# Weight tiles split one tile earlier in steps that aren't projections

**Trace summary.** The page is one execution under the profiler, slowest core; times in us unless marked ns, Lnnn a source line. Parts: engine busy times, 40 slices in busy tenths (PEclk is TensorE's granted clock), DMA queues, the critical chain, the costliest instruction groups (busy, mean ns, idle before and its releaser), DMA issues. The chain is left out here.

```text
span 1465.5 us, 22121 instructions
## 1 busy us (share of the span) xinstructions
PE 1267.6 (86%) x8336; PEld 1110.2 (76%) x8336; DVE 810.8 (55%) x1600; ACT 586.8 (40%) x1045; POOL 52.7 (4%) x57
## 2 busy tenths in 40 slices
PE   5989998988876998999999989997667998796896
PEld 5989897888865988888888878893334777685586
DVE  4755554569666755565664444427775522654653
ACT  4854346351211343433333345534343223353442
POOL 0000000002121000000000000000000000010000
PEclk9999999998987999999999989997887999588998
DMA  6454443432311442478846613320000221031030
GB/s 238 147 173 130 158 145 107 152 116 73 101 58 64 152 162 88 158 292 287 315 164 257 238 58 100 102 87 1 1 1 14 72 86 59 29 96 49 1 101 30
DMA packets 46809, 170.80 MB, mean 117 GB/s; under 512 B 5200, under 2 KB 5840, under 8 KB 46064
## 3 DMA queue, kind: packets, MB, share of 16 engines
q1 hardware_dynamic: 46080, 165.58, 33.5%
q0 software_dynamic: 624, 3.80, 0.8%
HBM read 168.31 MB, written 1.05 MB: 116 GB/s over the span
## 5 line engine op out<-in xcount | busy, mean ns | idle before, releaser
L1360 DVE TENSOR_TENSOR w_lo<-w_raw,w_hi 128x1024 fp32r<-128x1024 f32 (+1 forms) x264 | 318.5, 1213 | 221.8 <-ACT w_hi L1184 189.4
L1184 ACT CAST w_hi<-w_raw 128x1024 fp32r<-128x1024 f32 (+1 forms) x264 | 267.4, 1036 | 122.7 <-PE lin L978 90.0
L976 PE MATMUL lin<-XH,w_hi 128*128 128x256 f32 x448 | 132.0, 295 | 3.1 <-DVE w_lo L1360 3.1
L977 PE MATMUL lin<-XL,w_hi 128*128 128x256 f32 x448 | 129.9, 290 | 0.0
L978 PE MATMUL lin<-XH,w_lo 128*128 128x256 f32 x448 | 129.7, 290 | 0.0
L1032 PEld LDWEIGHTS sum_bank<-ones,sqr 128*128 128x128 f32 x528 | 81.0, 228 | 63.4 <-ACT sqr L1213 62.2
L1032 PE MATMUL sum_bank<-ones,sqr 128*128 128x2 f32 x528 | 80.7, 270 | 52.8 <-ACT sqr L1213 51.4
L976 PE MATMUL lin<-NH,w_hi 128*128 128x256 f32 x416 | 121.5, 292 | 0.0
L977 PE MATMUL lin<-NL,w_hi 128*128 128x256 f32 x416 | 119.0, 286 | 0.0
L978 PE MATMUL lin<-NH,w_lo 128*128 128x256 f32 x416 | 118.9, 286 | 0.0
L976 PEld LDWEIGHTS lin<-XH,w_hi 128*128 128x128 f32 x448 | 88.9, 198 | 6.2 <-issue 6.1
(11 more groups left out here) (325 smaller groups left out, 3105.2 us busy)
## 6 DMA issues: line engine op xcount, KB each, us to landing
w_raw<-in_ada SPq DMA_DIRECT2D x48, 512.0 KB, 5.7
w_raw<-in_w_out SPq DMA_DIRECT2D x24, 512.0 KB, 3.4
w_raw<-in_gate SPq DMA_DIRECT2D x22, 512.0 KB, 6.1
w_raw<-in_up SPq DMA_DIRECT2D x22, 512.0 KB, 3.8
w_raw<-in_ffn_out SPq DMA_DIRECT2D x16, 512.0 KB, 3.8
w_raw<-in_q SPq DMA_DIRECT2D x16, 512.0 KB, 4.0
w_raw<-in_z SPq DMA_DIRECT2D x16, 512.0 KB, 3.3
w_raw<-in_k SPq DMA_DIRECT2D x10, 512.0 KB, 3.4
```

What stands on the lines that cost most here:

```text
L976: nc.tensor.matmul(bank[:, 0:W], wh, moving(H, kk), start=first, stop=False)
L977: nc.tensor.matmul(bank[:, 0:W], wh, moving(L, kk), start=False, stop=False)
L1184: scal.copy(w_hi[:, i % HL, 0:n], raw[:, tile["i"] % RAW, 0:n]).then_inc(w_hi_ready, 1)
L1360: vec.tensor_sub(w_lo[:, i % HL, 0:n], raw[:, tile["i"] % RAW, 0:n], w_hi[:, i % HL, 0:n].bitcast(F32)).then_inc(w_lo_ready, 1)
```

**Timings so far.**

- median of three runs: 1466.19 us (1460.62 to 1467.33)
- the profiled execution's own time: 1467.33 us
- its span: 1465.5 us
- PE busy: 1267.6 us, 86%
- DVE busy: 810.8 us, 55%
- ACT busy: 586.8 us, 40%
- DMA packets moved: 170.80 MB, mean 117 GB/s
- granted TensorE clock, mean: 0.918

**Reference program.**

```python
def first_block(...):
    xn = rmsnorm(h, norm_mix_g[l])
    q_a, k_a, v_a, q_b, f_b, i_b, og_b, g_a, g_b = split_cols(xn @ w_in[l])
    y_a = moba_attention(q_a, k_a, v_a, positions) @ w_br_attn[l]
    y_b = hgrn2(q_b, f_b, i_b, og_b, lb_all[l], hgrn_norm_g[l]) @ w_br_hgrn[l]
    merged = jax.nn.sigmoid(g_a) * y_a + jax.nn.sigmoid(g_b) * y_b
    h = h + merged @ w_out[l]
    h = h + memory_cross_attention(rmsnorm(h, norm_x_g[l]), rmsnorm(mem, norm_mem_g[l]),
                                   wq_x[l], wkv_x[l], wo_x[l])
    hn = rmsnorm(h, norm_ffn_g[l])
    gu = hn @ w_ffn_in[l]
    h = h + (jax.nn.silu(gu[..., :FFN_HIDDEN]) * gu[..., FFN_HIDDEN:]) @ w_ffn_out[l]
    return rmsnorm(h, final_norm_g)

def second_block(...):
    for i in range(DEPTH_2):
        shift, scale, gate = adaln(c, ada_w[i], ada_b[i])
...
        h = rms_norm(x, pre_g[i]) * (1.0 + scale) + shift
        hc = rms_norm(xc, pre_g[i]) * (1.0 + cscale) + cshift
...
        x = x + gate * rms_norm(y, post_g[i])
```

**Patch.** In both walks of the step list, ScalarE's and VectorE's, a step that isn't a projection now calls `split` with a limit that is one tile higher. `pos` is the number of tiles that the projections so far have taken, `LOOK` is 3. Before a step of another kind, tiles up to `pos + 2` (exclusive) were prepared, which the last projection had already asked for; now it is up to `pos + 3`. The limit ahead of a projection stays as it was.

```diff
@@ -1328,7 +1328,7 @@ (ScalarE)
                         pos += tile["kind"] == "split"
                         stream = tile["i"] + 1
                 else:
-                    split(pos + LOOK - 1, stream)
+                    split(pos + LOOK, stream)
                     if kind == "adamm":
                         stream = s["stream"]
                 if kind in do:
```

**Forecast.** TensorE was taken to set the projections' pace, with slack in weight preparation. The terms 1.4 + 3 + 2 + 4 - 5 gave about 5 us slower: 1471 us, range 1459 to 1486.

**Outcome.** Slower: a run takes 2.4% more time than it did.

The changed kernel takes 1497.93 us in the median (1496.53 to 1500.08) against 1462.99 us for the kernel before measured beside it: a ratio of 1.0236, with a 95% interval of 1.0220 to 1.0251. It is about 35 us slower; the forecast was 5 us slower, from 1466 to 1471 us. The profiled execution has a span of 1499.7 us, 34.2 us more than before.

The account below looks back on a forecast made before the run.

Parts of the forecast that it names:

- a third tile's cast ahead of the first gains: At the start: the third tile must land and be cast before ScalarE's gains, about 1.4 us lost.
- an attention's start: After the last V copy: a cast and a subtraction stand ahead of the exponentials, some 1.2 to 2 us, twice.
- residual work and norms: Ahead of the residual work and after two norms: another 2 us lost together.
- TensorE's waits for prepared weights: TensorE's waits for w_lo in two groups, 5.5 and 3.9 us: about 5 us expected back.
- 4 us over four pairs: Recurrence beside the memory's V: the split reuses a buffer the pair still reads, VectorE waits for its end; 4 us lost.
- a later wait hides most of it: Recurrence: qk starts 5 us later, but the later wait of 4.49 us hides most of that.
- The rival explanation: Rival in the cast-ahead-of-copy run: the 1.2 us subtraction ahead of VectorE's other work costs, near 1497 us; no chance given.

Follow-up runs that it names:

- ScalarE's half alone: The changed kernel with VectorE's limit put back as before the change, ScalarE's one tile higher, against the kernel before: 1464.36 us, ratio 1.000.

**Why the prediction was wrong.**

**The outcome and its main cause.** The kernel became 35 us slower, 1497.9 us against 1463.0 us, where 5 us slower was forecast. The cause is on VectorE: with the higher limit it meets a subtraction ahead of its norm, recurrence and attention work, and this subtraction waits for a cast on ScalarE that comes late. With VectorE's limit put back alone the kernel took 1464.4 us, as fast as before. With VectorE's order kept as in the change and ScalarE alone making its cast ahead of its copy of a projection, it took 1481.3 us; so about half of the loss is the lateness of casts, with every subtraction where the change puts it. With the old limit beside the recurrence's V pairs on top, it took 1468.4 us: repairing both kinds of late casts brought 30 of the 35 us back. In the first attention the subtraction in front costs by itself; with it also taken out of the front there the kernel took 1458.1 us. The repairs bring back more than the loss because they leave a gain of the change in place, told below, so 30 us is not an exact share.

**The direction was right, and the small terms were partly right.** The forecast gave 1.4 us for a third tile's cast ahead of the first gains; the gains started 1.74 us later (13.71 instead of 11.97 us). It gave 1.2 to 2 us for an attention's start, where a cast now stands ahead of the exponentials; at the differential attention the distance from the last V copy to the first exponential grew from 2.78 us (987.18 to 989.96) to 3.66 us (1014.17 to 1017.83), 0.9 us. It gave 2 us for residual work and norms; the stretch from the recurrence to the last FFN input tile, in which much of that work lies, became 6.9 us shorter, so no run shows this term. It gave 5 us back from TensorE's waits for prepared weights, and of these 9.4 us only 2.5 us came back.

**The failed step: an added split was priced by its own duration.** The forecast took 1.04 us for a cast and 1.22 us for a subtraction, and named a wait only where the buffer of a pair is still in use. It did not follow the subtraction back to the cast, and the cast back to what stands ahead of it in ScalarE's program. At the first projections that is the copy of the projection, which waits for TensorE's end. VectorE idled 12.84 us there (5.89 us before), TensorE 8.58 us behind it (2.0 us before), and the granted TensorE clock was 0.84 instead of 0.91 from 20 to 40 us. The forecast had 1.4 us for all of the start. The first V product came 12.4 us later, and with the old limit in both engines up to the first attention the kernel took 1484.8 us, some 12.7 us less than with the full change. Before the change the cast that VectorE needed at this place was that of the tile before, which ScalarE made ahead of the copy (21.32 against 27.61 us), so VectorE ran alongside the projection. That overlap is what the change took away. ScalarE's half has a share in the start too, since with it alone the first V product came 7.8 us late, but it gave that back by the end.

The Trainium skill, "Trainium Architecture — The Big Picture", section "What this means for kernel authors", says that the engines are independent and that one doesn't block another unless a semaphore is put between them. This trace agrees: a subtraction on VectorE took 1212 ns after and 1213 ns before, a cast on ScalarE 1037 and 1036 ns, and what grew is VectorE's idle time that ended with a cast, from 189.4 to 302.0 us.

**The recurrence: mechanism right, term mis-sized.** The forecast said that beside the memory's V pairs the new split needs a buffer which the pair still reads, so that VectorE waits for the pair's end, and counted 4 us over four pairs. The waits are there, by way of ScalarE's cast behind its copy of the pair, 6.10, 4.74, 8.14 and 8.40 us, and the recurrence with the V pairs took 10.3 us longer; with the old limit beside the pairs alone the kernel took 1485.5 us, some 12.0 us less. The argument that a later wait hides most of it held for the first three pairs, which VectorE follows with work that needs TensorE anyway: from the first pair's copy to the last one's only 2.7 us were lost. It failed for the last pair, where VectorE had formed the operand 5.77 us ahead of the copy and now forms it 3.00 us behind, with a single later wait of 2.34 us to hide it. Behind that pair 7.4 us were lost.

**The first attention was missing from the sum.** The forecast counted only an attention's start. But the projections are interleaved with the heads, so the order changes in every round: the subtraction of 1.22 us now stands between the copy of a projection and the copy of the attention's values, and TensorE's next value products wait for it, 10.5 us in seven waits instead of 2.5 us. That stretch grew by 10.4 us, 8.0 us of it by this wait and 3.7 us by TensorE's busy time for the same products (204.0 instead of 200.4 us), at a granted clock of 0.95 instead of 0.98; other waits shrank a little. VectorE's old limit in this stretch alone, on top of the repairs of the late casts, brought the kernel from 1468.4 us to 1458.1 us. The rival explanation, that a subtraction in front of other work costs by its own length, is thus true here and for this part of the loss, though not for most of it.

**What stays open.** The stretch from the recurrence to the end of the FFN input gave 6.9 us back. With ScalarE's half alone the kernel also gained there (from 5.9 us behind to 1.8 us ahead), which ties this gain to ScalarE's earlier casts; which of its waits shortened was not isolated. Behind the FFN input the kernel lost 9.8 us in the profiled run. With VectorE's limit put back alone that stretch was 0.7 us shorter than before, and in the five other changed kernels, which keep VectorE's higher limit there, it was 2.1 to 6.1 us longer. So this part goes with VectorE's half too, but its size varies and no instruction was named for it.

**What to carry to other kernels.**

When two engines prepare something in sequence, follow an instruction that is moved earlier back through both programs: what it waits for, and what stands ahead of that on the other engine. Its own duration can be a tenth of its price: the subtraction takes 1.2 us here, and the first projections became 12 us longer. In this kernel preparing earlier cost least where the first engine's part came before its next wait, and where the early step stood behind the work that another engine was waiting for, not ahead of it.

**What the runs showed that was not expected.**

The repairs ended below the starting point: with the casts ahead of ScalarE's copies, the old limit beside the V pairs, and VectorE's old limit in the first attention, the kernel took 1458.1 us, a ratio of 0.9964 (0.9951 to 0.9977) to the kernel before. The stretch from the recurrence to the last FFN input tile was 6.6 us shorter there than before, as after the change (6.9 us), and the first attention 2.9 us. And ScalarE's half alone, at a ratio of 1.000 (0.9988 to 1.0011), was not without effect but a loss of 7.8 us at the start that was later made good.
